# Projection weighings, expert-stage orders and expert weight loads rearranged in a conv and mixture-of-experts layer

**Trace summary.** How to read it: one execution, slowest core, us unless ns; L and a number is a source line. 1 busy time by engine, 2 the same in 40 slices (tenths; PEclk the granted TensorE clock), 3 DMA queues, 4 the chain that set the end, 5 groups by cost and what they waited for, 6 DMA issues and landing times.

```text
span 989.1 us, 15361 instructions
## 1 busy us (share of the span) xinstructions
PE 889.0 (90%) x4475; PEld 731.1 (74%) x4476; DVE 568.6 (57%) x675; ACT 397.2 (40%) x518; POOL 396.1 (40%) x355
## 2 busy tenths in 40 slices
PE   3899899999999799999878998999999999988855
PEld 1787688788888688888867887777778778766631
DVE  2866546548468644543857777475544544456706
ACT  1331202012103355442137876474544544445704
POOL 3055134335237212223025767355434254255515
PEclk9999999999999799999898999999999999998976
DMA  8756523524323312144837999987866576584346
GB/s 304 292 181 207 214 82 88 164 71 142 91 65 103 132 43 85 64 160 175 306 123 265 330 349 363 328 311 248 273 211 200 185 252 192 192 293 110 103 115 277
DMA packets 53085, 190.25 MB, mean 192 GB/s; under 512 B 18089, under 2 KB 18729, under 8 KB 37425
## 3 DMA queue, kind: packets, MB, share of 16 engines
q1 hardware_dynamic: 45602, 169.51, 47.5%
q0 software_dynamic: 6400, 20.11, 8.8%
q10 hardware_dynamic: 1040, 0.07, 0.1%
HBM read 168.60 MB, written 24.22 MB: 195 GB/s over the span
## 4 chain that ended last, share of the span: by engine, by line
PE 64%; DVE 7%; issue 5%; POOL 5%; ACT 3%; DMA 3%; POOLq 1%; DVEq 0%; ACTq 0%; SPq 0%
PE ps L1863 7%; PE ps L1827 4%; PE ps L1828 4%; PE ps L1829 4%; PE ps L2019 4%; PE ps L2020 3%; PE ps L2021 3%; PE ps L2022 3%; PE ps L2024 3%; PE ps L2043 3%; PE ps L2023 3%; PE ps L2045 3%; PE ps L2044 3%; PE ps L1921 3%; PE ps L1923 3%
## 5 line engine op out<-in xcount | busy, mean ns | idle before, releaser
L1074 ACT ACTIVATE pr_hi<-raw_gu 128x1024 fp32r (+1 forms) x128 | 132.2, 1057 | 89.8 <-PE ps L2024 54.8
L710 POOL TENSOR_TENSOR mx<-taps,eye 128x640 f32<-128x640 f32 x64 | 102.3, 1623 | 134.2 <-PE ps L1863 134.0
L1507 DVE TENSOR_TENSOR pr_lo<-raw_gu,pr_hi 128x1024 fp32r<-128x1024 f32 x96 | 115.5, 1244 | 62.3 <-ACT pr_hi L1074 60.8
L789 POOL TENSOR_TENSOR pr_lo<-raw_gu,pr_hi 128x1024 fp32r<-128x1024 f32 x32 | 82.6, 2582 | 116.1 <-ACT pr_hi L1074 109.3
L1827 PE MATMUL ps<-wi_hi,sp_hi 128*128 128x512 f32 x256 | 104.1, 407 | 2.7 <-DVE sp_lo L1243 2.4
L1504 DVE TENSOR_TENSOR pr_lo<-raw_d,pr_hi 128x1024 fp32r<-128x1024 f32 x48 | 71.0, 1511 | 59.8 <-ACT pr_hi L1068 59.8
L1828 PE MATMUL ps<-wi_lo,sp_hi 128*128 128x512 f32 x256 | 101.1, 395 | 0.0
L1829 PE MATMUL ps<-wi_hi,sp_lo 128*128 128x512 f32 x256 | 101.1, 395 | 0.0
L1068 ACT ACTIVATE pr_hi<-raw_d 128x1024 fp32r (+1 forms) x64 | 67.2, 1061 | 67.0 <-PE ps L2024 66.0
L2019 PE MATMUL ps<-pr_hi,xt_hi 128*128 128x512 f32 x176 | 72.7, 413 | 19.6 <-POOL pr_lo L789 10.1
L1863 PEld LDWEIGHTS ps<-mx,ut 128*128 128x128 f32 x640 | 76.3, 195 | 9.2 <-ACT ut L952 5.2
(11 more groups left out here) (233 smaller groups left out, 1782.0 us busy)
## 6 DMA issues: line engine op xcount, KB each, us to landing
raw_d<-in_w_down SPq DMA_DIRECT2D x32, 1024.0 KB, 7.1
raw_gu<-in_w_gate SPq DMA_DIRECT2D x32, 1024.0 KB, 6.6
raw_gu<-in_w_up SPq DMA_DIRECT2D x32, 1024.0 KB, 7.1
ada_stage<-in_w_ada SPq DMA_DIRECT2D x64, 256.0 KB, 2.7
stage<-in_w_in SPq DMA_DIRECT2D x8, 1024.0 KB, 7.7
ada_first<-in_w_ada SPq DMA_DIRECT2D x3, 2048.0 KB, 15.3
xv<-in_x SPq DMA_DIRECT2D x4, 1024.0 KB, 16.7
f_rows<-zrow SPq DMA_DIRECT2D x8, 512.0 KB, 4.5
```

The source lines that it names most:

```text
L710: pool.tensor_tensor(mx[:, n % MSLOTS, :, :].rearrange("p d (i c) -> p d i c", i=NT), taps[:, q % 2, g, :].rearrange("p (d i) -> p d i", d ...
L1074: act.activation(pr_hi[:, slot_, :].rearrange("p (g n) -> p g n", g=2), raw_gu[:, bass.ds(q, 1), :, k, :].rearrange("p o g n -> p (o g) n" ...
L1507: dve.tensor_tensor(pr_lo[:, slot_, :].rearrange("p (g n) -> p g n", g=2), raw_gu[:, bass.ds(q, 1), :, k, :].rearrange("p o g n -> p (o g) ...
```

**Old kernel.**

| what | value |
|---|---|
| time, median of 3 runs | 989.35 us (988.1 to 991.92) |
| the profiled execution's own time | 990.78 us |
| its span in the profile | 989.1 us |
| TensorE matmul busy (PE) | 889.0 us, 90% |
| weight loads of TensorE (PEld) | 731.1 us, 74% |
| VectorE busy (DVE) | 568.6 us, 57% |
| ScalarE busy (ACT) | 397.2 us, 40% |
| GpSimd busy (POOL) | 396.1 us, 40% |
| mean HBM rate over the span | 195 GB/s |

**Computes.**

```python
mod = jax.nn.silu(c) @ w_ada[i] + b_ada[i]
sh1, sc1, ga1, sh2, sc2, ga2 = [m[:, None, :] for m in jnp.split(mod, N_MOD, axis=-1)]
h = rmsnorm(x, g_mix_pre) * (1 + sc1) + sh1
a, gt = jnp.split(h @ w_in + b_in, 2, axis=-1)          # 1024 -> 2 x 1024
u = a * jax.nn.sigmoid(gt)
u = depthwise_conv(u, w_dw, b_dw)                       # 31 taps along the tokens
y = jax.nn.silu(layernorm(u, ln_g, ln_b)) @ w_out + b_out
x = x + ga1 * rmsnorm(y, g_mix_post)
h = rmsnorm(x, g_ffn_pre) * (1 + sc2) + sh2
# grouped_moe: one of 4 groups, then 2 experts in it, by sigmoid affinities; gates normalised
for e in range(N_EXPERTS):
    he = jax.nn.silu(h @ w_gate[e]) * (h @ w_up[e])
    out = out + combine[:, e:e + 1] * (he @ w_down[e])
x = x + ga2 * rmsnorm(out, g_ffn_post)
```

**Patch.** It does five things. (1) The 64 weighings follow a table of projection tiles, one to three for each tile, without regard to quarters; the row sums (`SUMMED`), the mod rows (`ROW_AT`) and the loads of SyncE's queue (bias row, staged weights, taps, zeroing) move with them. (2) Expert weight loads no longer wait until certain former loads have landed, apart from those of the first two experts; they still wait until their buffer has been used. (3) GpSimd splits slot 3 of the second half of the gate and up tiles ahead of the scatter of the second tile, not behind both scatters. (4) The second tile's down product takes an order in pairs, with a wait of its own for each half. (5) The even tiles of the tail are no longer added on TensorE: the `residual` and `add_ffn` products and ScalarE's copies are gone, VectorE adds all eight tiles, and the last step's table word is read before the expert loop.

```diff
@@ -48,7 +48,13 @@
 NSTC = NST + 1
 CHUNKS = 6
 RING = 4
-W_LATE = 10
+
+WEIGHED = {1: (0,), 2: (1,), 3: (2,), 4: (3,), 5: (4,), 6: (5,), 7: (6,), 8: (7, 8), 9: (9, 10, 11), 10: (12, 13),
+           11: (14, 15), 13: (16, 17), 14: (18, 19, 20), 15: (21, 22, 23), 16: (24, 25, 26), 17: (27, 28, 29),
+           18: (30, 31), 20: (32, 33), 21: (34, 35, 36), 22: (37, 38, 39), 23: (40, 41, 42), 24: (43, 44, 45),
+           25: (46, 47), 27: (48, 49), 28: (50, 51, 52), 29: (53, 54, 55), 30: (56, 57, 58), 31: (59, 60, 61)}
+SUMMED = {12: (0, 0), 13: (0, 1), 19: (1, 0), 20: (1, 1), 26: (2, 0), 27: (2, 1)}
+ROW_AT = {17: 0, 24: 1, 31: 2}
 KB = 1024
 DG = D + NE
 F_LOADS = (slice(0, 1), slice(1, 2), slice(2, 4), slice(4, 8))
...
@@ -499,34 +502,51 @@
 
                 sp.dma_start(f_in[:, i, :], zrow[:, :]).then_inc(f_zeroed, 16)
 
-            for q in range(NQ):
-                for h in range(2):
-                    sp.wait_ge(wi_lo_done, 4 * q + (2 * h + 2))
-                    if q == NQ - 1:
-                        sp.dma_start(stage[:, h, :].rearrange("p (k n) -> p k n", k=2), w_out_t[:, 2 * h:2 * h + 2, :]).then_inc(stage_loaded[h], 16)
-                    else:
-                        load_win(q + 1, h)
-                for n in range(2 * KT):
-                    if q == 0 and 5 <= n < 5 + NT:
-                        zero_f(n - 5)
-                    if q == 0 and n == 2:
-                        load_x(3)
-                    if q == 0 and n == 4:
-                        load_small()
-                    if q >= 2 and n == 4:
-                        load_bdw(q)
-                    if q > 0 and n in (3, 5):
-                        store_total(q - 1, n // 2 - 1)
-                    if q > 0 and n == 8:
-                        load_total(q - 1)
-                    if q > 0 and n == 14:
-                        store_row(q - 1)
-                    if 1 <= q < NQ - 1 and n == 12:
-                        sp.wait_ge(m_done, QG * q)
-                        load_taps(q + 1)
-                    load_ada(q, n)
-                if q < NQ - 1:
-                    load_bin(q + 1)
+            def refill_win(q, h):
+
+                sp.wait_ge(wi_lo_done, 4 * q + (2 * h + 2))
+                if q == NQ - 1:
+                    sp.dma_start(stage[:, h, :].rearrange("p (k n) -> p k n", k=2), w_out_t[:, 2 * h:2 * h + 2, :]).then_inc(stage_loaded[h], 16)
+                else:
+                    load_win(q + 1, h)
+
+            refill_win(0, 0)
+            refill_win(0, 1)
+            for m in range(2 * KT * NQ):
+                q, n = m // (2 * KT), m % (2 * KT)
+                if m == 1:
+                    load_x(3)
+                if m == 2:
+                    load_small()
+                if 3 <= m < 7:
+                    zero_f(2 * m - 6)
+                    zero_f(2 * m - 5)
+                if m == 8:
+                    load_bin(1)
+                    refill_win(1, 0)
+                    refill_win(1, 1)
+                if m == 23:
+                    load_bin(2)
+                    refill_win(2, 0)
+                if m == 25:
+                    refill_win(2, 1)
+                if m == 42:
+                    load_bin(3)
+                    refill_win(3, 0)
+                if m == 44:
+                    refill_win(3, 1)
+                if m in (26, 45):
+                    load_bdw(2 if m == 26 else 3)
+                if m in (27, 46):
+                    sp.wait_ge(m_done, QG * (1 if m == 27 else 2))
+                    load_taps(2 if m == 27 else 3)
+                if q > 0 and n in (2, 3):
+                    store_total(q - 1, n - 2)
+                if q > 0 and n == 8:
+                    load_total(q - 1)
+                if q > 0 and n == 14:
+                    store_row(q - 1)
+                load_ada(q, n)
 
             for h in range(2):
                 sp.wait_ge(wo_lo_done[h], 2)
@@ -592,11 +612,9 @@
                     if ct is not None and j in (0, 2):
 
                         sp.wait_ge(pr_used, 12 * ct + (4 + 2 * j))
-                    if ct is not None and j == 1:
-                        sp.wait_ge(raw_loaded[b][5], ONE_DMA * b + 16 * t)
                     if ct is None and j == 1 and b == 1:
                         sp.wait_ge(raw_loaded[0][3], 16)
-                    if j == 3 or (j == 2 and ct is None):
+                    if j >= 2 and ct is None:
                         sp.wait_ge(raw_loaded[b][j - 2], ONE_DMA * b + 16 * t + 16)
                     src_w = (w_gate, w_up)[j % 2]
                     ks = slice(4 * (j // 2), 4 * (j // 2) + 4)
@@ -610,8 +628,6 @@
                 for h in range(2):
                     if h == 0:
                         sp.wait_ge(pr_used, 12 * ct + 24)
-                    elif tg is not None:
-                        sp.wait_ge(raw_loaded[bg][3], ONE_DMA * bg + 16 * tg + 16)
                     load_down(b, h, bass.ds(2 * t + b, 1))
 
             def ct_of(e):
@@ -644,11 +660,9 @@
             for j, ts in enumerate(F_LOADS):
                 sp.dma_start(f_all[:, ts, :], f_in[:, ts, :]).then_inc(fl[j], 16)
             out_t = out.rearrange("b (a i) d -> (b a) i d", i=NT)
-            for i in range(0, NT, 2):
-                sp.wait_ge(oa_done, i // 2 + 1)
+            for i in range(NT):
+                sp.wait_ge(o_done, i + 1)
                 sp.dma_start(out_t[:, i, :], x1[:, i, :]).then_inc(stored, 16)
-                sp.wait_ge(o_done, i // 2 + 1)
-                sp.dma_start(out_t[:, i + 1, :], x1[:, i + 1, :]).then_inc(stored, 16)
             sp.wait_ge(h2_stored[0], ONE_DMA + 16 * (NT // 2))
             sp.wait_ge(h2_stored[1], ONE_DMA + 16 * (NT // 2))
             sp.wait_ge(stored, 16 * NT)
@@ -860,11 +874,16 @@
                 w2 = pool.value_load(words[0:1, bass.ds(s + 1, 1)], min_val=0, max_val=(1 << 23) - 1)
                 with pool.If(((w2 >> 17) & 1) > 0):
                     gather(s + 2, 1, w.cn + 1 + w.hn, w.nbn + w.hn + 1)
-                scatter_both(s - 1, w.hp, w.nbp, w.cp)
+                before = (s - 1) + 0
+                n = (s - 1) + 1
+                scatter(0, 2 * (s - 1), w.cp + 1, before, n, w.nbp)
                 with pool.If(s + 1 < st):
                     low(12 * s + 19, w.en & 1, 0, 7, False).then_inc(pr_lo_pool, 1)
                 with pool.Else():
                     pool.wait_ge(tables, 1)
+                with pool.If(w.hp > 0):
+                    n = w.nbp + 1
+                    scatter(1, 2 * (s - 1) + 1, w.cp + 2, w.nbp, n, None)
                 pool.wait_ge(tables, 1)
 
 
@@ -1179,22 +1198,12 @@
             with act.Else():
                 y_0(0, w.c, last_st, last_st)
 
-            def summed_out(i):
-
-                b0 = SUM_BANK[i // 2]
-                act.wait_ge(turned_sum, i // 2 + 1)
-                act.activation(x1[:, i, :], ps[:, b0:b0 + 2, :].rearrange("p b n -> p (b n)"),
-                               ACT.Copy).then_inc(oa_done, 1)
-
             for i in range(NT):
                 act.wait_ge(fl[min(i, 2) if i < 4 else 3], 16)
                 if i > 0:
                     act.wait_ge(sqf_done, i)
                 act.activation(junk3[:, :], f_all[:, i, :], ACT.Square, scale=D ** -0.5,
                                accum_out=sf[:, 0, i:i + 1]).then_inc(sqf_done, 1)
-                if i >= 3 and i % 2 == 1:
-                    summed_out(i - 3)
-            summed_out(NT - 2)
 
 
         @block.vector
@@ -1334,58 +1343,46 @@
                     h_lo(i + 2)
                 if i == NT - 1:
                     split_lo(1, 0)
-                    weigh(0, W_LATE - 1)
                     split_lo(1, 1)
                 evacuate(0, i)
                 if i >= 1:
                     gate(0, i - 1)
-                    for n in (2 * i - 2, 2 * i - 1):
-                        if n < W_LATE - 1:
-                            weigh(0, n)
+                    for m in WEIGHED[i]:
+                        weigh(0, m)
             split_lo(1, 2)
             split_lo(1, 3)
             gate(0, NT - 1)
-            for n in range(W_LATE, 2 * NT):
-                weigh(0, n)
-
-            def weighed_before(q, i):
-
-                if q == 1:
-                    return ((), (), (0,), (2, 3), (4, 5, 6), (7, 8, 9), (10, 11), (12, 13))[i]
-                return ((), (0,))[i] if i < 2 else (2 * i - 2, 2 * i - 1)
-
             for q in range(1, NQ):
                 p = q - 1
-                t0 = 1 if q == 1 else 0
                 for i in range(NT):
-                    for n in weighed_before(q, i):
-                        weigh(q, n)
+                    tile_ = NT * q + i
                     if i == NT - 1 and q < NQ - 1:
                         split_lo(q + 1, 0)
                         split_lo(q + 1, 1)
                     evacuate(q, i)
-                    if t0 <= i < t0 + 2:
-                        summed_row(p, i - t0)
-                    if i == t0 + 1:
```

(75 more changed lines are left out.)

**Outcome.** Run time stayed within half a per cent, down by 0.33%.

The changed kernel takes 986.49 us (median of 20 runs, 984.55 to 990.42) against 990.13 us before (median of 20 runs, 987.07 to 992.62): a ratio of 0.9967, 95% interval 0.9957 to 0.9977. It is faster, by a third of a per cent; 1.5% was forecast, and the time lies above the range.

What follows compares the result with a forecast made beforehand. TensorE was taken to bound the kernel nearly everywhere, its matmuls filling 90% of the span. The terms, -4 + 4 - 8 - 1.5 - 6.5 + 1 = -15 us, gave 974 us, with a range of 967 to 983.

Steps and rivals of the forecast that it cites:

- the projection is even: Projection: 4 us gained by asking for the bias row earlier, about 4 us given back at the last tile.
- The loss at the last projection tile: Last projection tile: three weighings between evacuation and gate, 1.4 us each, delay the gate and give back about 4 us.
- The gain at the end of the first quarter: Projection, first quarter's end: asking earlier for the late bias row ends TensorE's 4.3 us wait, -4 us.
- The expert loop: Expert stage: earlier low part of slot 3 takes 8 us away, a wait for each half of the result copies 1.5.
- The last down product: End: table word read and residual products leave the chain (8.7 us), a split of perhaps 2 us is uncovered: -6.5 us.
- The tail: Tail: VectorE gets four more additions of 1.23 us, partly in time in which it was waiting: +1 us.
- The freer weight loads: Expert weight loads: freer loads gain little, since TensorE hardly waits for weights there.
- The way to the other side: Weight loads running together delay gathers and first chunks, 1.5 us in each of some 15 supertiles: 995 us; chance slower 0.03.

**Why the prediction was wrong.**

**What was forecast.** 974 us, 15 us less than before: the projection even (4 us gained at the end of the first quarter, 4 us lost at the end of the last), 8 and 1.5 us gained in the expert loop, 6.5 us at the last down product, 1 us lost in the tail. Measured were 986.5 us against 990.1 us, ratio 0.9967.

**The main cause.** The parts behind the projection gain 12.2 of the 15 us forecast for them, and the projection part, forecast as even, takes most of it back. With the expert stage and the tail changed alone, and the projection as before, the kernel took 978.7 us (ratio 0.9881). The rest of the change, the projection part, then costs 7.8 us (8.5 by the ratios). The greater part comes from one order in SyncE's queue: in projection tiles 15 and 23 a 1 MB refill of staged weights is issued ahead of the w_ada chunk of the third weighing. That chunk took 5.9 and 5.6 us to land instead of a median of 2.7, VectorE stood at its weighing, and the splits of the next quarter's weights, for which TensorE waited 3.7 and 3.4 us, stood behind it. With the refill issued behind the chunk, and nothing else changed, the kernel took 979.5 us (ratio 0.9888), 7.0 us less, and was level with the kernel that has the expert parts alone. The Trainium skill says of this in "Perfetto Trace Analysis", section "Tensor Engine Instruction (MATMUL, LD_WEIGHTS)", that VectorE, ScalarE and GpSimd execute strictly in order; the trace agrees: the first split starts at 170.52 us, as the late weighing (169.85 us, 0.75 us long) ends, though ScalarE had finished the last of the high parts that the splits read at 162.0 us.

**The step that failed first: "the projection is even".** It looked at the end of the first and of the last quarter, and at nothing between. The diff holds the refill ahead of the chunk in plain sight, and three weighings on two buffers ahead of a split; I priced the weighings by their arithmetic (1.4 us each, about what they take beside GpSimd) and not by the landing of their chunks. So the step that came out as nothing, 4 us gained less 4 us lost, was a loss of 7.8 us. Idle time of VectorE in the main group of weighings, put down to chunks not landed, rose from 16.2 to 35.4 us, while their busy time fell from 68.2 to 57.9 us. A weighing then costs what its load costs, and where it stands ahead of something TensorE wants, TensorE pays it.

**The loss at the last projection tile, forecast 4 us, was twice as large, and its mechanism was only half right.** From the last projection tile to the first expert product the changed kernel takes 8.6 us more (216.0 against 207.4). I blamed the arithmetic of the three weighings between the tile's evacuation and its gate, 4.2 us; it was 2.2 us (0.75 each), and VectorE stood 2.1 us waiting for a chunk between them. With the gate put first the wait for it fell from 6.9 to 2.7 us, but a new wait of 3.4 us came up behind it and the time stayed at 986.4 us. What the runs point to is the backlog: at the last tile's evacuation VectorE has five weighings left instead of two, paced by their chunks, and the convolution's copies stand behind them. With the last tile emptied, on top of the mended refill, the kernel took 975.9 us, 3.5 us less (four executions of each, intervals that overlap), and that stretch 211.4 us, where it was 214.4. The last 4 us of it weren't recovered by any run here; the trace of that run shows VectorE waiting for chunks in the tiles that got four weighings.

**The gain at the end of the first quarter, forecast 4 us, was 11.4 us by projection tile 10, and its parts stay open.** I put TensorE's 4.3 us wait down to the late bias row alone. Of the 11.4 us 2.6 are there by tile 6, where a wait of 2.4 us for GpSimd's addition to the tokens (`xv`) has gone, 4.3 by tile 9, and 7.1 come between tiles 9 and 10, where the 4.3 us wait stood. In the kernel before, VectorE's evacuations of the second quarter stood behind six weighings that ended at 116.3 us and then 2.95 us behind the bias row. With only the bias row asked for earlier, the kernel before took 991.6 us, ratio 1.0013, no gain: the row's load waits for the last evacuation of the first quarter, it held SyncE's queue for 10.6 us, and the six weighings ended 3.1 us later. That run therefore separates nothing; what the spreading of the weighings gives and what the row gives there is not shown. The clock is part of it: between 113 and 140 us the granted clock was 0.94 before and 1.00 after.

**The expert loop: right in sum, for a reason that was partly another.** Forecast were 9.5 us; the loop became 10.0 us shorter with the expert parts alone. But TensorE's idle time in it fell by 4.1 us only: of the 10.1 us of waits for GpSimd's low part 5.0 remain and the 3.4 us for the result copies are gone, 8.5 us in all, but other waits for low parts grew from 10.5 us (5.6 and 4.9) to 14.9 us (8.1 and 6.8). The other 5.9 us came from the clock, whose mean rose from 0.97 to 0.99 in the loop (TensorE's busy time fell from 385.5 to 379.6 us for the same products); most of it at the loop's end, where the clock was 0.91 from 860 to 918 us before and 1.00 from 868 to 916 us after. That the sum came out near the forecast is in part luck. The order of GpSimd's work and that of the down product weren't tried apart.

**The last down product: mechanism right, size too high.** Forecast were 6.5 us, as reading the table word and the residual products leave the chain (8.7 us) and a split of some 2 us is uncovered. It starts 4.4 us earlier, measured from the last gate and up products, and ends only 3.2 us earlier. TensorE now waits 3.8 us ahead of it: the split ends at 935.8 us, and 1.3 us more pass before the first product, in which it waits for nothing that the profile shows. And the first nine products behind that wait are 0.43 us apart, the lower of the two clock levels (1.2 GHz), where they were 0.23 us apart before: the granted clock was 0.83 from 935 to 945 us in the changed kernel and 1.00 from 944 to 951 us in the one before, there right behind the residual products. That these had kept the clock up is read from the two traces; no run tries it alone.

**The tail, forecast to lose 1 us: it lost nothing.** From the start of the last down product to the end the changed kernel takes 1.0 us more, as forecast, but that is by luck. The down product itself takes 7.3 us instead of 6.1, at the lower clock; from its end to the end of the span it is 38.7 us against 38.9 before. So the products and copies that are gone make up for VectorE's four more additions; no run tries them apart.

**The freer weight loads: right.** With the landing waits put back the kernel took 987.9 us, ratio 0.9963 against 0.9967. None of TensorE's waits in either kernel is for a weight load. The way to the other side, freer loads that hold up gathers and first chunks by 1.5 us in each of some 15 supertiles, did not come about. (It was said to end at 995 us; 974 and 22.5 us are 996.5.)

**What to carry to other kernels.**

Price a helper job that is fed by a load by its load, not by its arithmetic: with two buffers the third such job in a row waits for a whole landing, and everything behind it on its engine waits too. When loads of one queue are reordered, look at what small, urgent load now stands behind a large one that isn't wanted yet; here two moved lines of that kind were worth 7 us of a 1 ms kernel. And before crediting a change with the wait that a chain shows last, read what stands in line ahead of it, and what the load that you ask for earlier waits for itself: a load issued early that must still wait holds every load behind it in its queue, here for 10.6 us.

**What the runs showed of the hardware that I had not expected.**

A 256 KB load issued 1.9 us behind a 1 MB load of the same queue took 5.9 us to land; issued ahead of it, it was used after 3.0 us. The Trainium skill, in "DMA: Bandwidth & Descriptors", section "Queues, rings and completion order", says that on each DMA engine the descriptors of a queue are taken in ring order; the traces agree with that.

The same weighing takes 0.75 us while GpSimd is idle (25 of the 56 of the main group in the changed kernel) and 1.25 to 1.8 us where all of it lies beside GpSimd's products of taps (15 of them; two together took 3.13 us from 287.8 us on, with GpSimd at work from 287.4 to 290.3).

A stage can gain from its clock more than from its waits: 5.9 of 10 us in the expert loop. And where work was taken off TensorE just ahead of a wait, the products behind the wait ran at the lower clock, as at the last down product.
